# A fused two-block transformer kernel: MLP output summed with tokens on partitions, and a new order of gates and norms in the first mixer

## The diff under test

**In the MLP** the operands of the `deep` slabs change places: the hidden activations (128 tokens) are stationary and the weights move, 512 columns at a time. A bank `n` then holds 128 tokens (`n // 2`) by 512 features (`n % 2`), tokens on partitions. 24 matmuls of 512 columns replace 48 of 256. The gate becomes a row spread over all partitions: eight float32 matmuls of 128 columns against the identity, between the last `wide` slab and the `deep` slab that follows it, copied to `gate_row` by ScalarE. The squares are summed along the row by ScalarE with the square itself (`accum_out`). The one-column sums and the 16 transposes go; the product with the gate is one operation of 128 x 512 per bank, and the scaling reads from SBUF.

**In the first mixer** the norm of q and k comes before the gates, the last five taps of v are put off, `softplus` loses a reciprocal and some small steps, and `mix(8)` moves behind the spreading of the gates. k is turned before v.

```diff
-            taps_of(5)
+            inverse("qk", small[0:8, 7, :], small[0:8, 6, :])
+            ...                                    # row_scales, qk_row: moved up
             dve.wait_ge(taken, s0 + MIX_AB + 1)
...
-            inverse("qk", small[0:8, 7, :], small[0:8, 6, :])
-            sub(s0 + MIX_AB + 3)
+            scale_qk(0)
             dve.wait_ge(*at("ab_exp", 1))
             dve.tensor_scalar(small[0:4, 3, :], small[0:4, 2, :], 1.0, None, ALU.add).then_inc(S("ab_one"), 1)
-            evac(7, cc[:, 0:2, :])
+            scale_qk(1)
...
-            st(dve.reciprocal(small[0:4, 1, :], small[0:4, 3, :]))
...
+            sub(s0 + MIX_AB + 3)
+            taps_of(4, (2, 3))
             dve.wait_ge(*at("g_exp", 3))
...
+            evac(8, cc[:, 2:4, :])
+            sub(s0 + 7 + 3)
+            taps_of(5)
+            sub(s0 + 8 + 3)
             evac(9, mpad[:, 0:2, 2:2 + T])
...
             mix(6)
-            mix(7)
             pe.wait_ge(*at("picks", 1))
             pe.wait_ge(*at("qk_row", 1))
             spread_rows("qk_spread", row_scales, 8, (0, 1, 2, 3))
-            mix(8)
+            mix(7)
...
+            mix(8)
             pe.wait_ge(*at("kb", 2))
...
+            def row_products(n, h, l, k, high, low, stop=False):
+                tk, half = n // 2, n % 2
+                for w, r in ((h, high), (h, low), (l, high)):
+                    mm = pe.matmul(ps[n][:, :], r[:, k, tk * P:(tk + 1) * P], w[:, k, half * 512:(half + 1) * 512],
+                                   start=False, stop=stop, skip_group_check=True)
+                return mm
...
-                deep(s + 1)
+                if k == MLP_STEPS - 1:
+                    pe.wait_ge(*at("gate_ready", 1))
+                    for t in range(KT):
+                        mm = pe.matmul(ps[5 + t // 4][:, (t % 4) * P:(t % 4 + 1) * P], mods[:, 3, t:t + 1].to_broadcast([P, P]), ident,
+                                       start=(t % 4 == 0), stop=True, skip_group_check=True)
...
+                deep_rows(s + 1, slab=s + 1)
...
+                act.activation(z_junk[:, n * 512:(n + 1) * 512], ps[n][:, :], ACT.Square, accum_out=z_sum[:, n:n + 1])\
+                    .then_inc(S("z_sq"), 1)
```

More of the change, by code:

```diff
@@ L619, in _ @@
             deep(N_SLABS - 1, N_SLABS - 1, "w_mlp_out_2", MLP_STEPS - 1)
-            for n, (half, tk) in enumerate(OUT_ORDER):
+            for n in range(4):
+                tk, half = n // 2, n % 2
                 sp.wait_ge(*at("out_ready", n + 1))
@@ L881, in first_tap @@
                     act.activation(qkv[:, t, :], qkvp[:, t, 0:T], ACT.Copy, scale=col("gdn_conv_w", t)).then_inc(S("first_tap"), 1)
-            for n in range(6):
+            for n in range(5):
                 cast(s0 + n + 3)
@@ L887, in _ @@
                     silu_qkv(n - 1)
-            cast(s0 + 6 + 3)
-            silu_qkv(5)
+            cast(s0 + 5 + 3)
             act.wait_ge(*at("con_rest", 16))
@@ L904, in _ @@
             act.activation(g_rows[0:4, :], g_cum[0:4, :], ACT.Copy).then_inc(S("g_high"), 1)
-            cast(s0 + 7 + 3)
-            cast(s0 + 8 + 3)
             for n in range(2):
@@ L916, in _ @@
             act.activation(exp_g, g_row[:, :, CH:2 * CH], ACT.Exp).then_inc(S("g_exp"), 1)
[L917 to L923, removed]
+            cast(s0 + 7 + 3)
+            cast(s0 + 8 + 3)
             act.wait_ge(*at("cols_ready", 1))
@@ L932, in _ @@
                     .then_inc(S("k_nat"), 1)
+            silu_qkv(4)
+            silu_qkv(5)
+            cast(s0 + 9 + 3)
+            act.wait_ge(*at("v_turned", 2))
+            for u in range(UNITS):
+                act.activation(v_beta[:, u * P:(u + 1) * P], ps[2 + u // 4][:, (u % 4) * P:(u % 4 + 1) * P], ACT.Copy,
+                               scale=cols[:, 8 + u:9 + u]).then_inc(S("v_nat"), 1)
+            cast(s0 + 10 + 3)
             cast(s0 + 11 + 3)
@@ L1393, in evac, with taps_of @@
                 dve.wait_ge(*at("mix_evac", n + 1))
-            def taps_of(n):
+            def taps_of(n, taps=range(1, 4)):
                 dve.wait_ge(*at("first_tap", 2 * n + 2))
-                for k in range(1, 4):
+                for k in taps:
                     for t in (2 * n, 2 * n + 1):
@@ L1851, in last_gate @@
                 g, r = VECS["g_post_mlp_2"]
-                st(dve.tensor_tensor(mods[:, 3, :], ada[:, gate], vec[:, g * P + r:g * P + r + KT], ALU.mult))
-                st.sync()
+                dve.tensor_tensor(mods[:, 3, :], ada[:, gate], vec[:, g * P + r:g * P + r + KT], ALU.mult)\
+                    .then_inc(S("gate_ready"), 1)
             relu(s0)
@@ L1954, in deep, with deep_rows @@
                                            start=False, stop=False, skip_group_check=True)
+                mm.then_inc(taken, 1)
+            def row_products(n, h, l, k, high, low, stop=False):
+                tk, half = n // 2, n % 2
+                for w, r in ((h, high), (h, low), (l, high)):
+                    mm = pe.matmul(ps[n][:, :], r[:, k, tk * P:(tk + 1) * P], w[:, k, half * 512:(half + 1) * 512],
+                                   start=False, stop=stop, skip_group_check=True)
+                return mm
+            def deep_rows(s, slab):
+                pe.wait_ge(low_done, s + 1)
+                h, l = (w[:, slab % SLOTS, :].rearrange("p (k m) -> p k m", k=2) for w in (wh, wl))
+                for k in range(2):
+                    for n in range(4):
+                        mm = row_products(n, h, l, k, fh, fl)
                 mm.then_inc(taken, 1)
@@ L2465, in _ @@
                     pe.wait_ge(*at("mlp_fl", i * 3 + (r + 1)))
-                    deep(i * 6 + (s + 1), slab=s + 1)
+                    deep_rows(i * 6 + (s + 1), slab=s + 1)
                 modulate(i + ADA_EARLY)
@@ L2471, in _ @@
                 wide(s, ps[4], xh, xl)
+                if k == MLP_STEPS - 1:
[3 more added lines that the diff above has]
+                                       start=(t % 4 == 0), stop=True, skip_group_check=True)
+                        if t % 4 == 3:
+                            mm.then_inc(S("gate_row"), 1)
+                    pe.wait_ge(*at("z_eps", 1))
+                    for tk in range(2):
+                        mm = pe.matmul(ps[7][:, T + tk:T + tk + 1], z_eps[:, tk * P:(tk + 1) * P], ones[:, 0:1], start=(tk == 0),
+                                       stop=True, skip_group_check=True)
+                    mm.then_inc(S("z_stat"), 1)
                 pe.wait_ge(*at("mlp_fl", k))
-                deep(s + 1)
+                deep_rows(s + 1, slab=s + 1)
             pe.wait_ge(*at("mlp_fl", MLP_STEPS))
```

144 lines of the change are left out of this document (75 added, 69 removed).

## What the kernel has to compute

```
# first mixer, gated delta rule: heads of 128, chunks
q, k, v = l2norm(heads(q)), l2norm(heads(k)), heads(v)
beta = sigmoid(b)
g = -exp(A_log) * softplus(a + dt_bias)
o = gated_delta_rule_chunked(q, k, v, g, beta)      # cumsum of g, triangular solve, scan over chunks
...
# second block, MLP
y = square(relu(h @ w_mlp_in)) @ w_mlp_out          # 1024 -> 4096 -> 1024
x = x + gate2 * rms_norm(y, g_post_mlp)             # gate2: a row of 1024 numbers
```

## Baseline

| of the profiled execution | |
|---|---|
| device time | 1055.89 us |
| span from first to last instruction | 1054.1 us |
| TensorE busy | 1031.5 us, 98% of the span |
| VectorE busy | 802.1 us, 76% |
| ScalarE busy | 495.7 us, 47% |
| GpSimd busy | 499.6 us, 47% |
| mean granted TensorE clock | 0.989 of full speed |
| the chain that ended last | 88% of it on TensorE |
| a slab of the first mixer, from the issue of its load to its landing | 5.4 us (median) |

### Its profile

The page is one execution under the profiler, slowest core; times in us unless marked ns, Lnnn a source line. Parts: engine busy times, 40 slices in busy tenths (PEclk is TensorE's granted clock), DMA queues, the critical chain, the costliest instruction groups (busy, mean ns, idle before and its releaser), DMA issues.

```text
span 1054.1 us, 19974 instructions
## 1 busy us (share of the span) xinstructions
PE 1031.5 (98%) x8249; PEld 1004.5 (95%) x8249; DVE 802.1 (76%) x798; ACT 495.7 (47%) x572; POOL 499.6 (47%) x291
## 2 busy tenths in 40 slices
PE   8999999999899999999999999999998999999998
PEld 7999999998899899999999999988988989999998
DVE  5788878888975668877677759988868688667754
ACT  6434343566531354443434655667645453343431
POOL 4466666400033007557577999999910004314400
PEclk9999999999899999999999999999998999999999
DMA  8967676744330266677776456563143617675731
GB/s 256 324 218 259 218 260 215 224 127 154 120 121 1 85 203 198 212 258 238 228 245 212 123 171 174 143 200 102 60 160 120 199 47 236 222 238 176 231 129 40
DMA packets 165999, 188.36 MB, mean 179 GB/s; under 512 B 10574, under 2 KB 155548, under 8 KB 165820
## 3 DMA queue, kind: packets, MB, share of 16 engines
q1 hardware_dynamic: 165580, 186.13, 55.3%
q0 software_dynamic: 192, 1.36, 0.4%
q10 hardware_dynamic: 176, 0.14, 0.1%
HBM read 186.58 MB, written 1.05 MB: 178 GB/s over the span
## 4 chain that ended last, share of the span: by engine, by line
PE 88%; POOL 4%; DVE 3%; ACT 2%; issue 1%; SPq 1%; DMA 1%; ACTq 0%; DVEq 0%; POOLq 0%
PE ps L1909 53%; PE ps L1953 19%; POOL work L744 2%; PE ps L2173 2%; PE ps L2119 2%; PE ps L2295 1%; POOL con L741 1%; PE ps L2043 1%; POOL work L737 1%; PE ps L1984 1%; SPq L515 1%; PE ps L2095 1%; PE ps L1967 1%; PE ps L1992 1%; PE ps L1920 1%
## 5 line engine op out<-in xcount | busy, mean ns | idle before, releaser
L1909 PE MATMUL ps<-xh,wh 128*128 128x256 f32 x1208 | 346.5, 287 | 5.2 <-DVE xl L1764 3.7
L1909 PE MATMUL ps<-xl,wh 128*128 128x256 f32 x1208 | 342.7, 284 | 0.0
L1909 PE MATMUL ps<-xh,wl 128*128 128x256 f32 x1208 | 342.6, 284 | 0.0
L1251 DVE TENSOR_TENSOR wl<-raw,wh 128x2048 fp32r<-128x2048 f32 x78 | 265.2, 3399 | 58.4 <-ACT wh L774 58.4
L1909 PEld LDWEIGHTS ps<-xh,wh 128*128 128x128 f32 x1208 | 232.6, 193 | 8.4 <-DVE xl L1764 4.4
L1909 PEld LDWEIGHTS ps<-xl,wh 128*128 128x128 f32 x1208 | 232.8, 193 | 0.1
L1909 PEld LDWEIGHTS ps<-xh,wl 128*128 128x128 f32 x1208 | 232.6, 193 | 0.0
L641 POOL TENSOR_TENSOR ada_raw<-ada_raw,c_act 128x2048 f32<-128x2048 f32 x24 | 87.6, 3650 | 295.0 <-DMA ada_raw<-in_w_ada 289.3
L774 ACT ACTIVATE wh<-raw 128x2048 fp32r<-128x2048 f32 x78 | 149.0, 1911 | 143.8 <-PE ps L1909 143.0
L1246 DVE TENSOR_TENSOR wl<-raw,wh 128x2048 fp32r<-128x2048 f32 (+1 forms) x74 | 183.1, 2479 | 41.7 <-ACT wh L768 41.1
L768 ACT ACTIVATE wh<-raw 128x2048 fp32r<-128x2048 f32 (+1 forms) x74 | 139.0, 1881 | 86.3 <-PE ps L1909 67.3
(11 more groups left out here) (400 smaller groups left out, 1659.8 us busy)
## 6 DMA issues: line engine op xcount, KB each, us to landing
raw<-in_ffn_w_in SPq DMA_DIRECT2D x43, 1024.0 KB, 7.5
ada_raw<-in_w_ada SPq DMA_DIRECT2D x24, 1024.0 KB, 5.3
raw<-in_ffn_w_out SPq DMA_DIRECT2D x22, 1024.0 KB, 4.9
raw<-in_w_in SPq DMA_DIRECT2D x18, 1024.0 KB, 5.3
raw<-in_w_mlp_in SPq DMA_DIRECT2D x16, 1024.0 KB, 5.4
raw<-in_w_mlp_out SPq DMA_DIRECT2D x16, 1024.0 KB, 4.9
raw<-in_w_mix_in SPq DMA_DIRECT2D x14, 1024.0 KB, 5.4
raw<-in_w_mix_out SPq DMA_DIRECT2D x4, 1024.0 KB, 5.1
```

The costliest lines, as they stand in the source:

```text
L1251: dve.tensor_tensor(wl[:, s % SLOTS, :], raw[:, s % SLOTS, :], wh[:, s % SLOTS, :].bitcast(F32), ALU.subtract).then_inc(low_done, 1)
L1909: mm = pe.matmul(bank[:, m * T:(m + 1) * T], w[:, k, m * P:(m + 1) * P], r[:, k, :], start=(m == 0 and k == 0 and j == 0), stop=(k == KT - ...
```

## A guess before measuring

The prediction took TensorE, busy for 98% of the span, as the bound. Its terms, -8.0 - 2.9 + 1.8 + 0.3 - 4.1 = -12.9 us, gave 1043.0 from the profiled 1055.9, adjusted to 1043.3 us; range 1040.5 to 1047.5.

## Measured

Change in run time: -1.1%.

The changed kernel took **1044.8 us** (median of four runs, 1044.16 to 1045.35), the kernel before on the same chip 1056.33 (1054.52 to 1056.68): ratio 0.9894, 95% interval 0.9877 to 0.9911. The forecast was 1043.3, with a range of 1040.5 to 1047.5. The profiled execution took 1045.35 us with a span of 1043.5, 10.6 us less than before.

A forecast was written before the change was run, and what follows sets the result against it.

The forecast's parts named there:

- The mixer, -8.0: First mixer's new order: 8.0 us saved, from about 5.4 of TensorE idle time and 2.8 of low clock.
- Idle time before the spreading: Sign in the first mixer: TensorE stands idle no more than 0.5 us before the matmuls that spread rows.
- The chain through `cast`, `sub` and evacuation: Sign in the first mixer: the chain of waits goes through these steps between 280 and 300 us.
- the only wait before `mix(10)` to `mix(12)`: Sign in the first mixer: a TensorE wait of over a microsecond there would show the forecast wrong.
- The second part of level 0: Sign at the inverse behind the first mixer: it starts at 299.2 us, where before it started at 307.15.
- The new wait in the mixer: Rival: a forgotten step delays `mix(12)`, keeping 4 to 6.6 of the 8.0 us; 1044.7 to 1047.3 us, chance 0.24.
- The MLP's products, -2.9: MLP `deep` slabs: 5.46 us each at 227.4 ns a product, taken from attention's values; 2.9 us saved.
- wide products save nothing: Rival in the MLP's `deep` slabs: at 234.6 ns a product the 2.9 us are gone; 1046.2 us, chance 0.07.
- The gate's row, +1.8 and +0.3: MLP, between two slabs: eight new float32 matmuls cost 1.8 us, the moved epsilon term 0.3; `gate_ready` costs nothing.
- The tail, -4.1: End of the MLP: last product to last scaling takes 3.3 us instead of 7.4, saving 4.1.
- More than that: Rival: one later clock fall goes away or products take under 227.4 ns; 1040 to 1041 us, chance 0.06.
- The sum: Whole kernel: mixer, products, gate's row, epsilon term and tail together give -12.9 us.

The follow-up runs named there:

- experiment 5: The kernel before with ten dummy matmuls filling TensorE's 4.6 us wait in the first mixer: 1054.16 us against 1056.6.
- experiment 6: The changed kernel with the old softplus correction (a reciprocal and six small steps more) in the new order: 1049.66 us.
- experiment 4: The changed kernel with the MLP's rounded hidden activations kept in `yh`, `yl` instead of `fh`, `fl`: 1042.82 us.
- experiment 9: The changed kernel with one unused tile of 8 floats a row (32 bytes) declared ahead of `fh` and `fl`: 1040.21 us.
- experiment 11: The changed kernel with unused tiles of 24 floats ahead of `xh` and 32 floats ahead of `fh`: 1044.01 us in one run.
- experiment 12: The changed kernel with 8 unused floats ahead of `xh` and 232 ahead of `yh`: 1031.25 us.
- experiment 7: The changed kernel with only the high half of the MLP's hidden activations in `yh`, the low half still in `fl`: 1044.45 us in one run.

## Review

### Why the prediction was right, point by point

- **The mixer, -8.0: -7.64 measured.** Idle time before the spreading was 0.5 and 0.1 us, as forecast, and the clock 1.00. The chain through `cast`, `sub` and evacuation is there; the only wait before `mix(10)` to `mix(12)` is 0.08 us, before `mix(12)` at 292.80. The second part of level 0 starts at 300.60, which is 299.5 without the late start, against the forecast 299.2: the two spreadings took 1.19 us each and not 1.0, although had 1.2 for one of them. Experiment 5 shows that the clock has a price beside the wait, experiment 6 that softplus carries half.
- **The new wait in the mixer** did not come, though SiLU of v is done at 284.22, one microsecond before it is needed. The added table load took 1.28 us, and the next instruction starts at 283.07, 0.01 later. The drain of 1380 ns that the Trainium skill (ScalarE: Activation LUTs, What ACT_TABLE_LOAD costs) adds to every switch isn't in this trace either.
- **The MLP's products, -2.9: this is the term that was mis-sized.** It measured -0.6, 5.60 us a slab instead of 5.46. The step that failed is "the trace shows the form itself, with the same types and sizes, so I take its 227.4". Type and size were the same, but not the distance of the two operands in SBUF: 0 in attention's values, 416 in the MLP. At 233.3 ns a product costs nearly twice the 117.3 of the form that it replaces. The kernel shows the difference in itself: the last slab, whose stationary tiles are `xh` and `xl` at distance 0, takes 228.4 ns a product. The place is shown to be the cause (experiments 4 and 9); the rule behind it isn't. The rival "wide products save nothing" was nearly true on the chip, at 233.3 against its 234.6, and experiment 4 shows that it isn't the form's own price. The isolated gap that the Trainium skill gives (TensorE: Matmul & The Clock Gate, section Back-to-back issue gap), 109.2 and 215.8 ns, would by an estimate of 24 times 215.8 put the slab at 5.2 us. No slab here reached it: the shortest had 113.8 and 227.9.
- **The gate's row, +1.8 and +0.3:** 1.78 and 0.34, and nothing waits for `gate_ready`.
- **The tail, -4.1:** 3.33 us where there were 7.41, so -4.08. The read of the accumulator takes 0.19 us and starts 0.49 after the square does, so it adds 0.1 to the 0.60 and not 0.2; the gaps took that up.
- **More than that.** One of the two later falls of the clock is gone, 1.7 us, with no change in the code there: the part of this rival that the trace of before couldn't decide. It goes with the mixer: the 16 matmuls behind it take 3.72 us in all seven profiles of the new order with the tiles where they were, 5.41 in the four with the old order, and 5.41 to 5.51 again in experiments 9, 11 and 12, with the new order and shorter slabs. Why it went and the other stayed isn't settled.
- **The sum** was -12.9 us, and the spans give -10.6. The 2.3 between them: +2.3 from the products, +0.4 from the mixer and +1.1 from the late start, -1.3 from the clock (1.7 less 0.4) and -0.2 from hundredths all along the MLP. Between the medians the difference is smaller, 1043.3 against 1044.8, since the profiled execution of after was its slowest. That it is so small is partly luck: the fall of the clock that went wasn't in the sum, and its 1.3 us pay for more than half of the products' 2.3.

### What to carry to other kernels

Take the cost of a matmul from a row of the same form only if its operands also lie at the same distance in SBUF. Where TensorE is the bound, a spare tile ahead of the activations is a cheap experiment: here 4.6 us with one of 32 bytes, 13.6 with one of 32 and one of 928, more than the whole change. When an engine waits for a chain of small operations, reorder by who waits first and put off what nobody waits for, and count a wait of TensorE with the low clock behind it. The shortened end of the program (4.1 us) was the term that came most exactly: no other work lies beside it.

### What the runs showed of the hardware

- A matmul in the rounded type takes 113.8 to 120.0 ns for 256 moving columns, and 227.9 to 233.8 for 512, at full clock, by where its tiles lie. Moving all tiles by 32 bytes changes nothing, moving one tile against the others up to 5%. Distances that agree modulo 512 bytes agreed in time in three pairs (0, 32 and 448), but no law between the distances shows, experiment 7 doesn't fit, and the cause is open: no run looks behind the times. What `xh` would take at 448, where its slabs might save as much again, wasn't tried.
- The best distance for one direction isn't the best for the other: 32 bytes is good for moving activations (5.60) and bad for stationary ones (5.61, against 5.47 at 0).
- A fall of the clock depends on what TensorE did before: filled with dummy work, the same wait left it at 1.00 (experiment 5). The length of the wait isn't all: after 1.8 us of idle time at the same place the clock fell in the kernel before and not in the changed one.
- Two executions of kernels with the same beginning can differ by 1.1 us after 28 us, and keep that difference.
